# Routed experts of an MoE layer: three SBUF places per expert instead of two, waits counted in blocks, and fewer table look-ups

## The chip, the cores and the metric

The kernel runs on one core of one Trainium2 chip. The metric is the device time of one execution in microseconds (us), lower is better.

## What is computed

One layer of a diffusion backbone over 512 tokens of width 1024: three mixers, an output projection with a gated residual, then an MoE layer, a second gated residual and a final RMSNorm. Only the MoE is touched:

```python
scores = sigmoid(h @ w_router); eidx = top_k(grouped sel, 8)         # 64 experts, 8 for each of 512 tokens
for blk in blocks:                                                   # tokens sorted by expert
    xb  = h_pad[tok]                                                 # gather rows
    hid = silu(xb @ w_gate[e]) * (xb @ w_up[e])                      # 1024 -> 256
    acc = acc.at[tok].add((hid @ w_down[e]) * w[:, None])            # 256 -> 1024
shared = (silu(h @ ws_gate) * (h @ ws_up)) @ ws_down
x = x + gt2 * (shared + routed)
return rmsnorm(x, g_final)
```

## The kernel before

All matrix products take fp32 operands split into a high part (`..._hi`, fp32r, made by ScalarE) and a low part (`..._lo`, the rest, made by VectorE); each product is three matmuls (`mm3`: hi·hi, lo·hi, hi·lo). Abbreviations of the profile: PE is TensorE, ACT ScalarE, DVE VectorE, POOL GpSimd, SP the engine that issues the weight DMAs.

**Ahead of the loop** one block of code computes the router, the order of the tokens and a table, `blktab`, with a column for each block of 128 token slots: the expert of the block, whether the block begins a new expert, how many experts began so far, the place of its weights, and from which finished block on that place may be refilled. The shared expert runs here too; its result is copied to `shacc` (L1592). The residual stream `x1`, the gate `gt2` and `shacc` stay in SBUF for the last stage.

**The expert loop** works through the blocks, two to a loop round, the first six written out. An expert's weights come in three parts of 1 MB: part 0 is half of gate and up (two DMAs of 512 KB), part 1 the other half, part 2 is down (one DMA). Each lands in `wraw` (L1408, L1411), ACT makes `mhi` of it (L1684), DVE makes `mlo` over the raw data (L1741). A block that continues the expert of the block ahead of it loads and splits nothing. There are two places of three parts. The engines work in different iterations on a block. In iteration b:

- SP `load`: parts 0 and 1 of block b, then part 2 of block b-1. Each part waits for its own user: part 0 until the first half of gate/up of the last block that used the place is through, part 1 for gate/up, part 2 for down (`gu0_done, gu_done, dn_done`).
- PE: `turn_rows` of b (eight transposes of the gathered rows, L1792), `turn_hidden` of b-2 (two transposes, L1802), `gate_up` of b-1 (24 matmuls), `down` of b-2 (12 matmuls).
- ACT: `rows_hi` of b (`xT_hi`, L1701), `hidden_hi` of b-2 (`hT_hi`, L1709), `result` of b-3 (half of `ysb`, L1717), split of parts 0 and 1 of b, `silu` of b-1 (`msg`, L1692), split of part 2 of b-1.
- DVE: `rows_lo` of b, `hidden_lo` of b-2, the other half of `ysb` of b-3, low parts 0 and 1 of b, `hidden` of b-1 (`mhid`, L1749), low part 2 of b-1.
- POOL: gather of the rows of b, scatter of the results of b-4 to DRAM.

Each engine takes its instructions strictly in this written order, so a wait of one instruction holds all behind it. `dn_done` counts finished `down`s. Every `look` is a load of one table entry into a register (TENSOR_LOAD in the order of the program), and a part's load, split or product needs one to four of them.

**The last stage** reads the results back in eight parts of 2 MB (`yb`, three buffers), weights and adds them into `shacc` on DVE (L1921), with three of eight on PE (L1952), multiplies by `gt2`, adds `x1` and normalises.

Of the kernel before, what the change touches and what calls it, by code (L numbers as in the profile page):

```python
# [6 lines left out]
P = 128  # L7
D = 1024
# [107 lines left out]
def build(nc, x, c, ctx, c_ctx, w_mod, b_mod, g_norm1, g_norm2, w_in, na_rpb, w_branch_na, conv_w, w_branch_sc,  # L116
# [24 lines left out]
    with es:  # L141
# [1068 lines left out]
        h2_dram = dram("h2_dram", [SEQ, D])  # L1210
        with nc.Block() as block:
# [76 lines left out]
        blktab = at("blktab", [1, 6, P], 4, I32)  # L1288
        T_EXPERT, T_NEW, T_COUNT, T_FILLS, T_BEFORE, T_PLACE = range(6)
# [15 lines left out]
        def pk(name, shape, kb):  # L1305
# [27 lines left out]
        mhi = at("mhi", [P, 6, 2048], 104, R)  # L1333
        mlo = at("mlo", [P, 6, 2048], 152, R)
        wraw = at("wraw", [P, 6, 2048], 152)
# [12 lines left out]
        wland = [sem(f"expert_landed{i}") for i in range(6)]  # L1348
        mhi_done, mlo_done = ([sem(f"ex_{n}{pc}") for pc in range(3)] for n in ("hi", "lo"))
        (gu0_done, idx_done, idx_seen, xT_t, xT_hid, xT_lod,  # L1350
         gu_done, silud, mhidd, hT_t, hT_hid, hT_lod, dn_done, y_a, y_d, slot_done, xg_zero, place_free) = (sem(n) for n in (
             "ex_half_used idx_col idx_seen ex_xT ex_xT_hi ex_xT_lo "
             "ex_gate_up ex_silu ex_hid ex_hidT ex_hidT_hi ex_hidT_lo ex_down y_act y_dve slot_col ex_x_zero ex_place_free".split()))
# [37 lines left out]
        def load(sp, i, u, back, k, pc):  # L1391

            b, par, there = block_of(i, u, back, k)
            if not there:
                return
            new = look(sp, T_NEW, b, 2)
            for place in range(2):
                with sp.If(new == place + 1):
                    e, n, before = (look(sp, row, b, most) for row, most in ((T_EXPERT, NE - 1), (T_COUNT, NE), (T_BEFORE, NBLK)))
                    s = 3 * place + pc  # L1400
                    with sp.If(n > 2):

                        sp.wait_ge((gu0_done, gu_done, dn_done)[pc], before)
                        sp.sem_inc(place_free, 1)
                    if pc < 2:
                        for g, w in enumerate((w_exp_gate, w_exp_up)):
                            src = w[0][DS(e, 1)].rearrange("a (p c) f -> p (a c f)", p=P)[:, 4 * FF * pc:4 * FF * (pc + 1)]
                            sp.dma_start(wraw[:, s, 4 * FF * g:4 * FF * (g + 1)], src).then_inc(wland[s], 16)  # L1408
                    else:
                        src = w_exp_down[0][DS(e, 1)].rearrange("a (p c) n -> p (a c n)", p=P)  # L1410
                        sp.dma_start(wraw[:, s], src).then_inc(wland[s], 16)  # L1411
# [15 lines left out]
        with nc.Block() as block:  # L1427
            @block.sync
            def _(sp):
# [12 lines left out]
                for u in range(2):  # L1442
                    load(sp, 0, u, 0, None, 0)
                    load(sp, 0, u, 0, None, 1)
                    load(sp, 0, u, 1, None, 2)
# [29 lines left out]
            def _(dve):  # L1475
# [74 lines left out]
                dch(dve, dve.tensor_reduce(col(T_COUNT), isbegun[:, :], AX.X, ALU.add))  # L1550
                dve.tensor_scalar(col(T_BEFORE), late8[:, 1:2], 1.0, 0.0, ALU.subtract, ALU.max)
                dve.scalar_tensor_tensor(out=half[:, 1:2], in0=late8[:, 0:1], scalar=1.0, in1=iota[:, 0:1], op0=ALU.subtract, op1=ALU.is_equal)
                dch(dve, dve.tensor_scalar(half[:, 0:1], col(T_COUNT), 0.5, 0.75, ALU.mult, ALU.subtract))
                dch(dve, dve.tensor_scalar(half[:, 0:1], half[:, 0:1], ROUND, ROUND, ALU.add, ALU.subtract))
                dve.tensor_scalar(col(T_FILLS), half[:, 0:1], 1.0, None, ALU.add)
                dch(dve, dve.scalar_tensor_tensor(out=col(T_PLACE), in0=half[:, 0:1], scalar=-2.0, in1=col(T_COUNT), op0=ALU.mult, op1=ALU.add))
                dch(dve, dve.tensor_tensor(col(T_NEW), col(T_PLACE), half[:, 1:2], ALU.mult))
                dve.tensor_scalar(col(T_PLACE), col(T_PLACE), 1.0, None, ALU.subtract).then_inc(blk_done, 1)
                dve.wait_ge(blk_t, 1)
                dch(dve, dve.tensor_copy(blktab[0:1, 0:4, :], PS[0:1, B_CT, :].rearrange("p (r b) -> p r b", r=4)))  # L1560
                dve.tensor_copy(blktab[0:1, 4:6, :], PS[0:1, B_RK, 0:2 * P].rearrange("p (r b) -> p r b", r=2)).then_inc(tab_done, 1)
# [27 lines left out]
                for tile in CH[("down",)]["tiles"]:  # L1589
                    dve.wait_ge(tile_done, tile["n"] + 1)  # L1590
                    t, h = divmod(tile["t"], 2)
                    dve.tensor_copy(shacc[:, t, 512 * h:512 * h + 512], PS[:, tile["bank"], :]).then_inc(emptied["D"], 1)  # L1592

            @block.tensor
            def _(pe):
# [22 lines left out]
                for row in range(6):  # L1618
                    mm = pe.matmul(PS[0:1, B_CT if row < 4 else B_RK, row % 4 * P:(row % 4 + 1) * P], blkcol[:, row:row + 1], ident[:, :],
                                   start=True, stop=True)  # L1620
# [15 lines left out]
        with nc.Block() as block:  # L1636
            @block.sync
            def _(sp):
                def body(i, u, k):
                    load(sp, i, u, 0, k, 0)  # L1640
                    load(sp, i, u, 0, k, 1)
                    load(sp, i, u, 1, k, 2)
                steps(sp, body, 1, first=2)

            @block.gpsimd
            def _(pool):

                def scatter(i, u, k):
# [10 lines left out]
                    pool.wait_ge(y_d, b + 1)  # L1659
# [13 lines left out]
            def _(act):  # L1673
                def hi(i, u, back, k, pc):

                    b, par, there = block_of(i, u, back, k)
                    if not there:
                        return
                    new = look(act, T_NEW, b, 2)
                    for place in range(2):  # L1680
                        with act.If(new == place + 1):
                            s = 3 * place + pc
                            act.wait_ge(wland[s], look(act, T_FILLS, b, NE) * (32 if pc < 2 else 16))
                            act.activation(mhi[:, s, :], wraw[:, s], ACT.Copy).then_inc(mhi_done[pc], 1)  # L1684

# [25 lines left out]
                def result(i, u, k):  # L1711
                    b, par, there = block_of(i, u, 3, k)
                    if there:
# [3 lines left out]
                        act.activation(ysb[:, par, 0:512], PS[:, 4 + 2 * par, :], ACT.Copy).then_inc(y_a, 1)  # L1717
# [12 lines left out]
            def _(dve):  # L1730
                def lo(i, u, back, k, pc):

                    b, par, there = block_of(i, u, back, k)
                    if not there:
                        return
                    new = look(dve, T_NEW, b, 2)
                    for place in range(2):
                        with dve.If(new == place + 1):
                            s = 3 * place + pc
                            dve.wait_ge(mhi_done[pc], look(dve, T_COUNT, b, NE))  # L1740
                            dve.tensor_tensor(mlo[:, s, :], wraw[:, s, :], mhi[:, s, :].bitcast(F), ALU.subtract).then_inc(mlo_done[pc], 1)  # L1741

# [22 lines left out]
                def result(i, u, k):  # L1765
                    b, par, there = block_of(i, u, 3, k)
                    if there:
                        dve.wait_ge(dn_done, b + 1)
                        if some(b - 1):
                            dve.wait_ge(y_out[par], sent(i, u, 3))  # L1770
                        dve.tensor_copy(ysb[:, par, 512:], PS[:, 5 + 2 * par, :]).then_inc(y_d, 1)  # L1771

                def body(i, u, k):
# [10 lines left out]
            def _(pe):  # L1784
# [20 lines left out]
                def gate_up(i, u, k):  # L1805
                    b, par, there = block_of(i, u, 1, k)
                    if there:
                        count, place = look(pe, T_COUNT, b, NE), look(pe, T_PLACE, b, 1)
                        pe.wait_ge(xT_lod, b * 2 + 2)
                        for pc in range(2):  # L1810
                            pe.wait_ge(mlo_done[pc], count)
                            s = DS(place * 3 + pc, 1)
                            for c in range(4):
                                mm = mm3(pe, PS[:, par, :], xT_hi[:, par, 4 * pc + c], xT_lo[:, par, 4 * pc + c],
                                         mhi_gu[:, s, :, c, :], mlo_gu[:, s, :, c, :], pc == 0 and c == 0, pc == 1 and c == 3)
                            mm.then_inc(gu_done if pc else gu0_done, 1)

                def down(i, u, k):
                    b, par, there = block_of(i, u, 2, k)
                    if there:  # L1820
                        count, place = look(pe, T_COUNT, b, NE), look(pe, T_PLACE, b, 1)
                        pe.wait_ge(hT_lod, b + 1)
                        pe.wait_ge(mlo_done[2], count)
                        if some(b - 1):
                            pe.wait_ge(y_a, b - 1)
                            pe.wait_ge(y_d, b - 1)
                        s = DS(place * 3 + 2, 1)
# [6 lines left out]

# [171 lines left out]
```

## Time and profile before

| | us |
|---|---|
| median of 3 runs (1916.39 to 1926.83) | 1917.76 |
| the profiled execution | 1918.38 |
| its span, first to last instruction | 1916.4 |
| PE / DVE / ACT / POOL busy | 1644.7 / 1052.4 / 789.4 / 354.4 |
| expert loop, first to last transposed rows | 1074 to 1849 |

The span is cut by what runs in it: everything ahead of the expert loop, the loop, and the last stage. In the profile a row of a timeline gives start, duration, engine, line, operation, output and inputs, and in brackets the idle time ahead of it with what ended it. PE's matmul durations overlap; the distance between starts is the cost of one.

### The profile page before, as it was taken

To read this page: it belongs to the slowest core of one execution; us is meant where nothing else is said; L and a number is where in the kernel's file an instruction comes from. 1 tells how busy PE (TensorE), PEld (TensorE's weight loads), DVE (VectorE), ACT (ScalarE), POOL (GpSimd) and SP (SyncE) were. 2 spreads that over 40 slices of the span, in tenths; PEclk is the share of its full clock that TensorE was granted. 3 is DMA by queue.
4 is the path that set the end of the run, shared out by engine and by line. 5 is a ranking of instruction groups with operands and counts; after the bars stand their busy time and mean duration, and the time that the engine had idled before them with its cause. 6 is when DMAs were issued, how large, how long until landed. Compare 5 with 4: busy or idle time off the path is not lost. (4 is left out here: it accounts for less than half of the span.)

```text
span 1916.4 us, 31851 instructions
## 1 busy us (share of the span) xinstructions
PE 1644.7 (86%) x7656; PEld 1316.0 (69%) x7657; DVE 1052.4 (55%) x1287; ACT 789.4 (41%) x1008; POOL 354.4 (18%) x316
## 2 busy tenths in 40 slices
PE   3898999977889889999768799989988988899844
PEld 1787888844657768888557677777777766777631
DVE  2527852223654342243356666775766777667738
ACT  3315641234533222222121355665655666455600
POOL 1000000000000000000010234543444454434420
PEclk9898999977899989999889899998999999999977
DMA  8221112204232312323321567886777788767737
GB/s 332 83 66 29 35 53 66 88 28 154 80 98 96 110 45 90 108 88 109 143 73 59 169 210 249 296 294 229 254 279 261 269 293 294 258 237 236 246 129 286
DMA packets 118118, 312.56 MB, mean 163 GB/s; under 512 B 39542, under 2 KB 41854, under 8 KB 109344
## 3 DMA queue, kind: packets, MB, share of 16 engines
q1 hardware_dynamic: 97824, 276.28, 42.3%
q0 software_dynamic: 20224, 35.37, 5.3%
q8 instruction: 40, 0.66, 0.1%
q14 instruction: 30, 0.25, 0.0%
HBM read 309.47 MB, written 40.81 MB: 183 GB/s over the span
## 5 line engine op out<-in xcount | busy, mean ns | idle before, releaser
L1741 DVE TENSOR_TENSOR mlo<-wraw,mhi 128x2048 fp32r<-128x2048 f32 x156 | 356.0, 2291 | 154.7 <-ACT mhi L1684 153.7
L1684 ACT ACTIVATE mhi<-wraw 128x2048 fp32r<-128x2048 f32 x156 | 297.0, 1917 | 140.9 <-DMA wraw<-in_w_exp_up_dram 67.0
L226 DVE TENSOR_TENSOR wlo<-raw,whi 128x2048 fp32r<-128x2048 f32 x51 | 116.6, 2291 | 308.7 <-ACT whi L218 308.7
L231 PE MATMUL PS<-mhi,xT_hi 128*128 x544 | 232.2, 427 | 52.3 <-issue 29.6
L218 ACT ACTIVATE whi<-raw 128x2048 fp32r<-128x2048 f32 x51 | 97.5, 1913 | 369.6 <-PE PS L233 367.2
L233 PE MATMUL PS<-mlo,xT_hi 128*128 x544 | 224.6, 413 | 0.0
L232 PE MATMUL PS<-mhi,xT_lo 128*128 x544 | 223.7, 411 | 0.0
L1661 POOL DMA_INDIRECT y_dram<-ysb,slotcur x68 | 115.9, 1705 | 385.0 <-DVE ysb L1771 380.4
L231 PE MATMUL PS<-hT_hi,whi 128*128 128x512 f32 x416 | 164.6, 396 | 14.0 <-PEq L1024 6.1
L231 PEld LDWEIGHTS PS<-mhi,xT_hi 128*128 128x128 f32 x544 | 110.4, 203 | 82.0 <-issue 60.1
L232 PE MATMUL PS<-hT_hi,wlo 128*128 128x512 f32 x416 | 163.8, 394 | 0.0
L233 PE MATMUL PS<-hT_lo,whi 128*128 128x512 f32 x416 | 163.7, 393 | 0.0
L1424 POOL DMA_INDIRECT xg<-h_dram,idxcur x68 | 117.4, 1727 | 58.2 <-POOL idxcur L1421 58.2
L233 PEld LDWEIGHTS PS<-mlo,xT_hi 128*128 128x128 f32 x544 | 109.1, 200 | 25.2
L232 PEld LDWEIGHTS PS<-mhi,xT_lo 128*128 128x128 f32 x544 | 110.1, 202 | 22.3
L231 PE MATMUL PS<-mhi,hT_hi 128*128 x272 | 106.0, 390 | 1.1 <-DVE hT_lo L1763 1.1
L233 PE MATMUL PS<-mlo,hT_hi 128*128 x272 | 106.4, 391 | 0.0
L232 PE MATMUL PS<-mhi,hT_lo 128*128 x272 | 105.8, 389 | 0.0
L231 PEld LDWEIGHTS PS<-hT_hi,whi 128*128 128x128 f32 x416 | 79.5, 191 | 31.9 <-DVE wlo L226 6.5
L1701 ACT ACTIVATE xT_hi<-PS 128x512 fp32r<-128x512 f32 x136 | 73.4, 592 | 67.0 <-PE PS L1792 65.8
L1756 DVE TENSOR_TENSOR xT_lo<-PS,xT_hi 128x512 fp32r<-128x512 f32 x136 | 87.2, 683 | 14.5 <-ACT xT_hi L1701 14.5
L233 PEld LDWEIGHTS PS<-hT_lo,whi 128*128 128x128 f32 x416 | 79.2, 190 | 16.8
(354 smaller groups left out, 2955.9 us busy)
## 6 DMA issues: line engine op xcount, KB each, us to landing
wraw<-in_w_exp_gate_dram SPq DMA_DIRECT2D x104, 512.0 KB, 4.4
wraw<-in_w_exp_up_dram SPq DMA_DIRECT2D x104, 512.0 KB, 5.5
wraw<-in_w_exp_down_dram SPq DMA_DIRECT2D x52, 1024.0 KB, 5.4
raw<-in_w_in_dram SPq DMA_DIRECT2D x36, 1024.0 KB, 5.0
wmr<-in_w_mod_dram SPq DMA_DIRECT2D x32, 512.0 KB, 4.2
yb<-y_dram SPq DMA_DIRECT2D x8, 2048.0 KB, 10.2
wm<-in_w_mod_dram SPq DMA_DIRECT2D x8, 1024.0 KB, 14.8
raw<-in_w_branch_gla_dram SPq DMA_DIRECT2D x4, 1024.0 KB, 4.9
```

The lines of the kernel that those rows point to most:

```text
L218: act.activation(whi[:, i % NSPLIT], raw[:, i % NRAW], ACT.Copy).then_inc(hi_done, 1)
L226: dve.tensor_tensor(wlo[:, i % NSPLIT], raw[:, i % NRAW], whi[:, i % NSPLIT].bitcast(F), ALU.subtract)\
L231: pe.matmul(o, ahi, bhi, start=start, stop=False)
L232: pe.matmul(o, alo, bhi, start=False, stop=False)
L233: return pe.matmul(o, ahi, blo, start=False, stop=stop)
L1424: pool.indirect_dma_start(xg[:, par, :], None, h2_dram, bass.IndirectOffsetOnAxis(ap=idxcur[:, par:par + 1], axis=0), bounds_check=SEQ - 1 ...
L1661: pool.indirect_dma_start(y_dram, bass.IndirectOffsetOnAxis(ap=slotcur[:, par:par + 1], axis=0), ysb[:, par, :], None, bounds_check=SEQ * ...
L1684: act.activation(mhi[:, s, :], wraw[:, s], ACT.Copy).then_inc(mhi_done[pc], 1)
L1701: act.activation(xT_hi[:, par, 4 * h:4 * h + 4, :], PS[:, 2 + h, :], ACT.Copy).then_inc(xT_hid, 1)
L1741: dve.tensor_tensor(mlo[:, s, :], wraw[:, s, :], mhi[:, s, :].bitcast(F), ALU.subtract).then_inc(mlo_done[pc], 1)
L1756: dve.tensor_tensor(xT_lo[:, par, 4 * h:4 * h + 4, :], PS[:, 2 + h, :], xT_hi[:, par, 4 * h:4 * h + 4, :].bitcast(F), ALU.subtract).then_i ...
```

## The change

- `mhi`, `mlo` and `wraw` get nine parts, that is three places (`NPL = 3`). For that, `x1` and `shacc` have to go: DVE forms `x1 + gt2 * shared` where it copied the shared result, SP writes it to DRAM ahead of the loop, ACT waits for that write once (block 1), and the last stage reads it and `gt2` back.
- SP issues an expert's three parts in one go, after one wait: until `down` of every block ahead of the start of the expert two ago is through (`T_BEFORE`, now from `late8[2]`).
- ACT and DVE split part 0 of block b first in their iteration, ahead of `rows_hi`, `hidden_hi`, `rows_lo` and `hidden_lo`; part 1 behind these; part 2 of the same block b last. Both halves of `ysb` are ACT's.
- The split counters now count blocks: a block without new weights adds one itself, so PE waits for `b + 1`. PE, ACT, DVE and SP take their table entries once a block.

```diff
-                    e, n, before = (look(sp, row, b, most) for row, most in ((T_EXPERT, NE - 1), (T_COUNT, NE), (T_BEFORE, NBLK)))
-                    s = 3 * place + pc
-                    with sp.If(n > 2):
-
-                        sp.wait_ge((gu0_done, gu_done, dn_done)[pc], before)
+                    e, before = look(sp, T_EXPERT, b, NE - 1), look(sp, T_BEFORE, b, NBLK)
+                    with sp.If(before > 0):
+
+                        sp.wait_ge(dn_done, before)
                         sp.sem_inc(place_free, 1)
...
+                    for pc in range(3):
+                        s = 3 * place + pc
...
-                dve.tensor_scalar(col(T_BEFORE), late8[:, 1:2], 1.0, 0.0, ALU.subtract, ALU.max)
+                dve.tensor_scalar(col(T_BEFORE), late8[:, NPL - 1:NPL], 1.0, 0.0, ALU.subtract, ALU.max)
...
-                    dve.tensor_copy(shacc[:, t, 512 * h:512 * h + 512], PS[:, tile["bank"], :]).then_inc(emptied["D"], 1)
+                    half_cols = slice(512 * h, 512 * h + 512)
+                    dve.tensor_tensor(shacc[:, t, half_cols], PS[:, tile["bank"], :], gt2[:, half_cols], ALU.mult).then_inc(emptied["D"], 1)
+                    dve.wait_ge(emptied["D"], tile["nth"])
+                    dve.tensor_tensor(x1[:, t, half_cols], x1[:, t, half_cols], shacc[:, t, half_cols], ALU.add).then_inc(x1f, 1)
...
+                sp.wait_ge(x1f, 2 * TT)
+                sp.dma_start(x1_dram.rearrange("(t p) d -> p t d", p=P), x1[:, :, :]).then_inc(x1_out, 16)
...
                 def body(i, u, k):
+                    b, par, there = block_of(i, u, 0, k)
+                    if there:
+                        new, fills = look(act, T_NEW, b, NPL), look(act, T_FILLS, b, NE)
+                        if isinstance(b, int) and b == 1:
+                            act.wait_ge(x1_out, 16)
+                        hi(b, new, fills, 0)
                     rows_hi(i, u, k)
                     hidden_hi(i, u, k)
+                    if there:
+                        hi(b, new, fills, 1)
                     result(i, u, k)
-                    hi(i, u, 0, k, 0)
-                    hi(i, u, 0, k, 1)
                     silu(i, u, k)
-                    hi(i, u, 1, k, 2)
+                    if there:
+                        hi(b, new, fills, 2)
...
                 def body(i, u, k):
-                    rows_lo(i, u, k)
+                    b, par, there = block_of(i, u, 0, k)
+                    if there:
+                        new = look(dve, T_NEW, b, NPL)
+                        lo(b, new, 0)
+                    rows_lo(i, u, k)
                     hidden_lo(i, u, k)
-                    result(i, u, k)
-                    lo(i, u, 0, k, 0)
-                    lo(i, u, 0, k, 1)
+                    if there:
+                        lo(b, new, 1)
                     hidden(i, u, k)
-                    lo(i, u, 1, k, 2)
+                    if there:
+                        lo(b, new, 2)
...
+                        sp.dma_start(gt2[:, :], bass.AP(tensor=rows_dram.tensor, offset=3 * D, ap=[[0, P], [1, D]])).then_inc(gf_in, 16)
+                    if n == 1:
+                        sp.dma_start(xsh[:, :, :], x1_dram.rearrange("(t p) d -> p t d", p=P)).then_inc(xsh_in, 16)
```

On ScalarE, in one iteration of the loop before, the transposed rows and the hidden rows stand first and the split of part 0 follows them (`mhi<-wraw` is written once for each place, of which one is taken):

```order
L1701 ACTIVATE xT_hi<-PS 128x512 x2
L1709 ACTIVATE hT_hi<-PS 128x256
L1717 ACTIVATE ysb<-PS 128x512
L1385 TENSOR_LOAD blktab
L1385 ISA x2
L1681 COMPARE_AND_BRANCH
L1385 TENSOR_LOAD blktab
L1385 ISA x2
L1683 REGISTER_ALU
L1684 ACTIVATE mhi<-wraw 128x2048
```

On ScalarE, in the same place of the changed program, the two look-ups and the split of part 0 stand first:

```order
L1388 TENSOR_LOAD blktab
L1388 ISA x2
L1388 TENSOR_LOAD blktab
L1388 ISA x2
L1683 COMPARE_AND_BRANCH
L1685 REGISTER_ALU
L1686 ACTIVATE mhi<-wraw 128x2048
...
L1706 ACTIVATE xT_hi<-PS 128x512 x2
L1714 ACTIVATE hT_hi<-PS 128x256
```

The high part of the hidden rows of b-2 now stands behind the split of part 0 of b. VectorE's order is moved in the same way (`mlo`, then `xT_lo`, then `hT_lo`).

On SP, one part (here part 2) of one place in the loop before:

```order
L1398 COMPARE_AND_BRANCH
L1385 TENSOR_LOAD blktab
L1385 ISA x2
L1385 TENSOR_LOAD blktab
L1385 ISA x2
L1385 TENSOR_LOAD blktab
L1385 ISA x2
L1401 COMPARE_AND_BRANCH
L1401 UNCONDITIONAL_BRANCH
L1411 ISA
L1411 DMA wraw<-in_w_exp_down_dram 128x2048
```

On SP, all parts of one place in the changed program:

```order
L1401 COMPARE_AND_BRANCH
L1388 TENSOR_LOAD blktab
L1388 ISA x2
L1388 TENSOR_LOAD blktab
L1388 ISA x2
L1403 COMPARE_AND_BRANCH
L1403 UNCONDITIONAL_BRANCH
...
L1412 DMA wraw<-in_w_exp_gate_dram 128x1024
L1412 DMA wraw<-in_w_exp_up_dram 128x1024
L1415 DMA wraw<-in_w_exp_down_dram 128x2048
```

Three groups of look-ups, waits and issues became one. The wait sits in the branch row of L1403 (L1401 before), ahead of all five DMAs; SP has 169 look-ups in its whole program before and 57 now.

## Rows read from the trace of the kernel before

**Rows 1.** Page, groups of instructions: weight splits (busy, mean ns | idle before).

```profile
L1741 DVE TENSOR_TENSOR mlo<-wraw,mhi 128x2048 fp32r<-128x2048 f32 x156 | 356.0, 2291 | 154.7 <-ACT mhi L1684 153.7
L1684 ACT ACTIVATE mhi<-wraw 128x2048 fp32r<-128x2048 f32 x156 | 297.0, 1917 | 140.9 <-DMA wraw<-in_w_exp_up_dram 67.0
...
L1756 DVE TENSOR_TENSOR xT_lo<-PS,xT_hi 128x512 fp32r<-128x512 f32 x136 | 87.2, 683 | 14.5 <-ACT xT_hi L1701 14.5
```

**Rows 2.** Instructions of tile `xT_hi` on ACT, two a block (first and last start).

```profile
L1701 ACT ACTIVATE xT_hi<-PS x136: 575/593/602, 1075.5 to 1813.5; 128x512 fp32r<-128x512 f32 x136
```

**Rows 3.** A stretch of the last stage: busy us of PE, PEld, DVE, ACT, POOL; clock; DMA share; GB/s.

```profile
1856.00:1896.00 40.00, 25.52 (x42) 10.18 (x43) 36.18 (x36) 2.30 (x4) 9.82 (x14) 0.76 1.00 410
```

**Rows 4.** Timeline of ACT: the rows that open blocks 15, 22, 43, 52 to 55.

```profile
1222.62 1.09 ACT L1701 ACTIVATE xT_hi<-PS 128x512 fp32r<-128x512 f32 x2 [0.31 <-PE PS L1792]
...
1307.95 1.09 ACT L1701 ACTIVATE xT_hi<-PS 128x512 fp32r<-128x512 f32 x2 [0.20 <-PE PS L1792]
...
1538.20 1.07 ACT L1701 ACTIVATE xT_hi<-PS 128x512 fp32r<-128x512 f32 x2
...
1647.36 1.08 ACT L1701 ACTIVATE xT_hi<-PS 128x512 fp32r<-128x512 f32 x2
...
1660.45 1.09 ACT L1701 ACTIVATE xT_hi<-PS 128x512 fp32r<-128x512 f32 x2 [0.30 <-PE PS L1792]
...
1669.85 1.08 ACT L1701 ACTIVATE xT_hi<-PS 128x512 fp32r<-128x512 f32 x2 [3.30 <-PE PS L1792]
...
1680.73 1.09 ACT L1701 ACTIVATE xT_hi<-PS 128x512 fp32r<-128x512 f32 x2
```

**Rows 5.** Timeline of SP: ahead of the loop, and in it.

```profile
1046.78 0.37 SPq L1408 DMA_DIRECT2D wraw<-in_w_exp_gate_dram  x1
...
1058.40 0.34 SPq L1408 DMA_DIRECT2D wraw<-in_w_exp_gate_dram  x1
...
1544.61 0.34 SPq L1408 DMA_DIRECT2D wraw<-in_w_exp_gate_dram  x1
...
1556.45 0.34 SPq L1408 DMA_DIRECT2D wraw<-in_w_exp_gate_dram  x1
```

**Rows 6.** Page: DMA issues, KB each, median us to landing; and tile `wraw`.

```profile
wraw<-in_w_exp_gate_dram SPq DMA_DIRECT2D x104, 512.0 KB, 4.4
wraw<-in_w_exp_up_dram SPq DMA_DIRECT2D x104, 512.0 KB, 5.5
...
DMA to landing us min/median/max: 3.4/5.1/8.3
```

**Rows 7.** Timeline of PE and SP: first and last matmul of one `down`, and the issue behind it.

```profile
1117.36 0.39 PE L231 MATMUL PS<-mhi,hT_hi 128*128 x1
...
1119.85 0.40 PE L233 MATMUL PS<-mlo,hT_hi 128*128 x1
...
1120.49 0.34 SPq L1411 DMA_DIRECT2D wraw<-in_w_exp_down_dram  x1
```

**Rows 8.** All groups of instructions of the loop: the low part of the hidden rows.

```profile
L1763 DVE TENSOR_TENSOR hT_lo<-PS,hT_hi 128x256 fp32r<-128x256 f32 x68 | 28.2, 415 | 10.4 <-issue 7.9 <-ACT hT_hi L1709 2.5
```

**Rows 9.** Timeline of PE after a wait, and the stretch behind it.

```profile
1548.56 0.50 PE L1802 MATMUL PS<-ident,mhid 128*128 128x128 f32 x2 [2.14 <-DVE mhid L1749]
1550.42 0.54 PE L231 MATMUL PS<-mhi,xT_hi 128*128 x1 [1.36 <-issue]
...
1551.00:1554.00 3.00, 3.00 (x8) 2.32 (x8) 3.00 (x6) 1.84 (x1) 1.23 (x2) 0.50 0.99 333
```

**Rows 10.** Instructions of tile `shacc`: the copy of the shared result (ns min/median/max).

```profile
L1592 DVE COPY shacc<-PS x8: 691/692/692, 1063.0 to 1072.5; 128x512 f32<-128x512 f32 x8
```

**Rows 11.** Last stage, timelines: PE's waits for `yb`; DVE's first product of part 3.

```profile
1872.17 6.79 PE L1952 MATMUL PS<-yb,diag 128*128 128x512 f32 x12 [2.96 <-DMA yb<-y_dram]
1881.84 7.07 PE L1952 MATMUL PS<-yb,diag 128*128 128x512 f32 x12 [2.88 <-DMA yb<-y_dram]
...
1877.80 2.69 DVE L1921 SCALAR_TENSOR_TENSOR shacc<-yb,wk,shacc 128x1024 f32<-128x1024 f32 x2
```

More of the change, by code:

```diff
@@ L1284, in build @@
         tokidx = at("tokidx", [P, NBLK], 202.5, U32)
-        blktab = at("blktab", [1, 6, P], 4, I32)
-        T_EXPERT, T_NEW, T_COUNT, T_FILLS, T_BEFORE, T_PLACE = range(6)
+        blktab = at("blktab", [1, 5, P], 4, I32)
+        T_EXPERT, T_NEW, T_FILLS, T_BEFORE, T_SLOT = range(5)
+        NPL = 3
         blkcol = at("blkcol", [P, 8], 203.5)
@@ L1328, in build @@
         turn_banks = list(range(8))
-        mhi = at("mhi", [P, 6, 2048], 104, R)
-        mlo = at("mlo", [P, 6, 2048], 152, R)
-        wraw = at("wraw", [P, 6, 2048], 152)
+        mhi = at("mhi", [P, 3 * NPL, 2048], 52, R)
+        mlo = at("mlo", [P, 3 * NPL, 2048], 124, R)
+        wraw = at("wraw", [P, 3 * NPL, 2048], 124)
         mhi_gu, mlo_gu = (t[:, :, :].rearrange("p s (g c f) -> p s g c f", g=2, c=4) for t in (mhi, mlo))
@@ L1389, in sent, with load @@
             return i * 16 + ((u - back) // 2) * 16
-        def load(sp, i, u, back, k, pc):
-            b, par, there = block_of(i, u, back, k)
+        def load(sp, i, u, k):
+            b, par, there = block_of(i, u, 0, k)
             if not there:
                 return
-            new = look(sp, T_NEW, b, 2)
-            for place in range(2):
+            new = look(sp, T_NEW, b, NPL)
+            for place in range(NPL):
                 with sp.If(new == place + 1):
-                    e, n, before = (look(sp, row, b, most) for row, most in ((T_EXPERT, NE - 1), (T_COUNT, NE), (T_BEFORE, NBLK)))
-                    s = 3 * place + pc
-                    with sp.If(n > 2):
-                        sp.wait_ge((gu0_done, gu_done, dn_done)[pc], before)
+                    e, before = look(sp, T_EXPERT, b, NE - 1), look(sp, T_BEFORE, b, NBLK)
+                    with sp.If(before > 0):
+                        sp.wait_ge(dn_done, before)
                         sp.sem_inc(place_free, 1)
[L1405 to L1411, printed above, removed]
+                    for pc in range(3):
+                        s = 3 * place + pc
+                        if pc < 2:
+                            for g, w in enumerate((w_exp_gate, w_exp_up)):
+                                src = w[0][DS(e, 1)].rearrange("a (p c) f -> p (a c f)", p=P)[:, 4 * FF * pc:4 * FF * (pc + 1)]
+                                sp.dma_start(wraw[:, s, 4 * FF * g:4 * FF * (g + 1)], src).then_inc(wland[s], 16)
+                        else:
+                            src = w_exp_down[0][DS(e, 1)].rearrange("a (p c) n -> p (a c n)", p=P)
+                            sp.dma_start(wraw[:, s], src).then_inc(wland[s], 16)
         def gather(pool, i, u, k):
@@ L1554, in _ @@
[L1554 to L1558, printed above, removed]
+                dch(dve, dve.tensor_reduce(half[:, 0:1], isbegun[:, :], AX.X, ALU.add))
@@ L1617, in _ @@
                 pe.wait_ge(blk_done, 1)
-                for row in range(6):
+                for row in range(5):
                     mm = pe.matmul(PS[0:1, B_CT if row < 4 else B_RK, row % 4 * P:(row % 4 + 1) * P], blkcol[:, row:row + 1], ident[:, :],
@@ L1639, in body @@
                 def body(i, u, k):
[L1640 to L1643, printed above, removed]
+                    load(sp, i, u, k)
+                steps(sp, body, 0, first=2)
             @block.gpsimd
@@ L1673, in _, with hi @@
             def _(act):
[L1674 to L1680, printed above, removed]
+                def hi(b, new, fills, pc):
+                    for place in range(NPL):
                         with act.If(new == place + 1):
                             s = 3 * place + pc
-                            act.wait_ge(wland[s], look(act, T_FILLS, b, NE) * (32 if pc < 2 else 16))
+                            act.wait_ge(wland[s], fills * (32 if pc < 2 else 16))
                             act.activation(mhi[:, s, :], wraw[:, s], ACT.Copy).then_inc(mhi_done[pc], 1)
+                    with act.If(new == 0):
+                        act.wait_ge(mhi_done[pc], b)
+                        act.sem_inc(mhi_done[pc], 1)
                 def silu(i, u, k):
@@ L1730, in _, with lo @@
             def _(dve):
[L1731 to L1737, printed above, removed]
+                def lo(b, new, pc):
+                    for place in range(NPL):
                         with dve.If(new == place + 1):
                             s = 3 * place + pc
-                            dve.wait_ge(mhi_done[pc], look(dve, T_COUNT, b, NE))
+                            dve.wait_ge(mhi_done[pc], b + 1)
                             dve.tensor_tensor(mlo[:, s, :], wraw[:, s, :], mhi[:, s, :].bitcast(F), ALU.subtract).then_inc(mlo_done[pc], 1)
+                    with dve.If(new == 0):
+                        dve.wait_ge(mlo_done[pc], b)
+                        dve.sem_inc(mlo_done[pc], 1)
                 def hidden(i, u, k):
@@ L1803, in turn_hidden, with gate_up, down @@
                         mm.then_inc(hT_t, 1)
-                def gate_up(i, u, k):
+                def gate_up(i, u, k, slot, pc):
                     b, par, there = block_of(i, u, 1, k)
                     if there:
[L1808 to L1818, printed above, removed]
+                        if pc == 0:
+                            pe.wait_ge(xT_lod, b * 2 + 2)
+                        pe.wait_ge(mlo_done[pc], b + 1)
+                        s = DS(slot + pc, 1)
+                        for c in range(4):
+                            mm = mm3(pe, PS[:, par, :], xT_hi[:, par, 4 * pc + c], xT_lo[:, par, 4 * pc + c],
+                                     mhi_gu[:, s, :, c, :], mlo_gu[:, s, :, c, :], pc == 0 and c == 0, pc == 1 and c == 3)
+                        if pc:
+                            mm.then_inc(gu_done, 1)
+                def down(i, u, k, slot):
                     b, par, there = block_of(i, u, 2, k)
                     if there:
-                        count, place = look(pe, T_COUNT, b, NE), look(pe, T_PLACE, b, 1)
-                        pe.wait_ge(hT_lod, b + 1)
-                        pe.wait_ge(mlo_done[2], count)
+                        pe.wait_ge(mlo_done[2], b + 1)
                         if some(b - 1):
                             pe.wait_ge(y_a, b - 1)
-                            pe.wait_ge(y_d, b - 1)
-                        s = DS(place * 3 + 2, 1)
+                        pe.wait_ge(hT_lod, b + 1)
+                        s = DS(slot + 2, 1)
                         for c in range(2):
@@ L1833, in down, with slot_of @@
                         mm.then_inc(dn_done, 1)
+                def slot_of(i, u, back, k):
+                    b, par, there = block_of(i, u, back, k)
+                    return look(pe, T_SLOT, b, 3 * NPL - 3) if there else None
+                last_slot = [None]
                 def body(i, u, k):
+                    before = last_slot[0] if u and k is None else slot_of(i, u, 2, k)
+                    slot = last_slot[0] = slot_of(i, u, 1, k)
                     turn_rows(i, u, k)
                     turn_hidden(i, u, k)
-                    gate_up(i, u, k)
-                    down(i, u, k)
+                    gate_up(i, u, k, slot, 0)
+                    gate_up(i, u, k, slot, 1)
+                    down(i, u, k, before)
                 steps(pe, body, 3)
```

59 lines of the change are left out of this document (33 added, 26 removed).

## The prediction

> **What bounds the kernel now.** I read the page's groups first, to count the work: `mhi` and `mlo` are made 156 times, three parts of 52 experts [rows 1], and `xT_hi` 136 times, twice for each of 68 blocks, the first at 1075.5 and the last pair at 1813.0 us [rows 2]. So 16 blocks continue an expert. From first to last block the loop takes 737.5 us, 11.0 a block on average.
>
> Then I read ACT's timeline block by block. A pair of `xT_hi` opens a block; the splits between two pairs tell whether it is new: three for a new block behind a new one, two for a new one behind a repeat, one for a repeat behind a new one. That gives the repeats: blocks 2, 4, 6, 9, 12, 22, 24, 28, 33, 36, 40, 52, 54, 58, 60 and 67. Where repeats and new blocks alternate, a block costs what PE's own work costs: block 53 takes 1669.85 - 1660.45 = 9.40 us, and the even ones somewhat more, block 54 10.88 (a loop round begins there). In the long runs of new blocks it is more: seven (15 to 21) take 1307.95 - 1222.62 = 85.3 us, nine (43 to 51) 1647.36 - 1538.20 = 109.2 us, both 12.1 to 12.2 a block [rows 4].
>
> What sets those 12.1 us is SP. Ahead of the loop SP waits for nothing, and its four issues of a part 0 or 1 start between 1046.78 and 1058.40, 3.87 us apart: table look-ups and branches, as the two issues themselves take under a microsecond. In the run of new blocks the same pace is seen: from 1544.61 three parts further is 1556.45, 11.8 us [rows 5]. SP can't feed an expert faster than about 12 us, and PE then waits for `mhid`, which stands behind late splits on DVE [rows 9]. Bytes are not the limit: an expert is 3.15 MB, which at the 410 GB/s of the last stage [rows 3] takes 7.7 us.
>
> **The change in the loop.** It takes SP's pace away: three look-ups and five issues an expert. But it also moves when a load may start, and what stands behind it. I went through both.
>
> *When a load may start.* Before, part 0 of block b in a run of new blocks waited for the first half of `gate_up` of b-2, which PE does in the middle of iteration b-1. Now all parts wait for `down` of b-3, the last thing PE does in iteration b-1. The third place lets an expert be kept longer, but one wait on `down` for the whole expert gives that away: for parts 0 and 1 the release is about half an iteration later than before.
>
> *What stands behind it.* ACT now takes the split of part 0 of b first, and `hidden_hi` of b-2 is behind it; on DVE `hidden_lo` is behind low part 0 and `rows_lo`. `down` of b-2, in the same iteration b, needs `hidden_lo` of b-2. And `down` of b-2 is what releases the loads of b+1. So a closed ring has come about, once round for each new block:
>
> - last matmul of `down` to SP's issue: 1119.85 + 0.40 to 1120.49, 0.24 us [rows 7]
> - gate and, 0.43 later, up land: 0.43 + 5.5 = 5.93 [rows 6]
> - high part 0: 1.92; low part 0: 2.29 [rows 1]. `rows_hi` and `hidden_hi` run on ACT beside the latter
> - `rows_lo`, two of 0.68: 1.37 [rows 1]; `hidden_lo` 0.42 [rows 8]
> - `down`: from 1117.36 to 1119.85 and one more start, 2.7 [rows 7]
> - four hand-overs, together 0.2
>
> The sum is 15.1 us. Beside it lie PE's transposes and `gate_up` (9.4 less `down`, 6.7 us), so PE stands idle for some 5 us ahead of `down`; the loads of parts 1 and 2 (7.7 us of bytes in all); and the second result copy that ACT takes over.
>
> *How often.* A load has room of one iteration for each repeated block that the two experts ahead of it hold, since `T_BEFORE` is the start of the expert two ago. By the list of repeats, 25 new blocks have no room: 15 to 21, 27, 31, 32, 39, 43 to 51, 57, 63 to 66. 24 have one or two iterations, and the first three don't wait. The same 25 blocks took 295.1 us before, 11.8 a block: 194.5 for the two runs of rows 4, 100.6 for the other nine by the same view. **Ring: 25 x (15.1 - 11.8) = +82 us.**
>
> *The clock.* After PE stood idle for 2.14 and 1.36 us, the granted clock was 0.50 in the next stretch, 1.2 GHz instead of 2.4 [rows 9]; a low stretch lies behind many of the waits of before. Now an idle time of 5 us stands ahead of every `down` of the 25. At half clock its twelve matmuls would take 2.7 us more, if none of it is low, 0. I take 1.0, since a low stretch can begin in the idle time. **+25 us**, bounds 0 and 68.
>
> *The other blocks.* Blocks 2 to 66 less the 25 are 40, and took 425 us. With SP's pace gone and one or more iterations of room they should fall to PE's floor. By rows 4 that is 9.4 for odd and up to 10.9 for even ones; with 10.5 for 23 even and 9.4 for 17 odd ones it is 401. **-24 us**, bounds 0 and -40. PE's look-ups of `down` were hidden behind 24 matmuls, and the two ahead of `gate_up` are now ahead of the transposes: they cost the same there, so I book nothing for them; if they were all saved, it is the -40. DVE loses 0.68 a block and ACT gains 0.61; ACT's work for a new block is then 3 x 1.92 + 3.2 = 9.0, still under 9.4, so both at nothing (if ACT's look-ups and hand-overs show, 0.7 on 40 blocks is +28).
>
> **Start and end.** The shared result's copy, 0.69 [rows 10], becomes two instructions of about that length, eight times; PE delivers a tile each (1072.5 - 1063.0)/7 = 1.36, so DVE falls behind by 0.1 a tile and does one more: +1.5. The 2 MB store runs while ACT splits block 0; ACT waits for it ahead of block 1, and by 410 GB/s it is through within a few us: another +1.5, bounds 0 and 6. **+3.** In the last stage 2 MB of `x1` and 0.5 MB of `gt2` are put ahead of part 2 of `yb`, 2.6 MB at 410 GB/s [rows 3] = 6.4 us. Parts arrive 4.84 apart (1872.17 and 1881.84 are two of them), so part 3 was there at 1877.0 and DVE took it at 1877.80 [rows 11]: 0.8 of room. That leaves +5.6, less something for the first product that no longer reads `shacc`. **+5**, bounds 2 and 7.
>
> **Sum.** 82 + 25 - 24 + 3 + 5 = +91. The profiled execution took 1918.4, and the median of runs is 1917.8: I predict 2010.
>
> **A rule weighed.** The landing of a pair, 5.93 us, is the largest link of the ring [rows 6], a median over transfers that met others. The Trainium skill, "DMA: Bandwidth & Descriptors", section "Anatomy of one DMA", puts a transfer at about 2.0 us plus its bytes by 436 GB/s; it is fitted on the GpSimd path. By that the pair of 1.05 MB would be an estimated 4.4 us, the ring 13.6, and the kernel about 1972 us. The row is longer than that, and the sum above goes by the row. Whether a queue that is empty at the release lands as the page has it no row of before can show.
>
> **The rivals.**
>
> *Quick landing.* SP's queue is idle at the release and nothing competes; the quickest transfer took 3.4 us [rows 6]. Then the ring is 15.1 - 2.1 = 13.0, PE's idle time 3 us, and with half of the clock term it is 25 x 1.2 + 12 - 24 + 8 = +26, 1944. For it: the median is of a busy queue. Against: gather and scatter of a block start near the same moment.
>
> *SP was the bound and nothing takes its place* (the other side). If high part 0 found its data landed, all blocks would run at PE's floor, some 10.0 on average: 25 x (10.0 - 11.8) - 24 + 8 = -61, 1858. For it: SP's pace is plainly seen, and three places sound like a block more of time. Against: the wait on `down` of b-3. It decides where the ring falls under 12.2 us, which asks for a landing in 3 us, or for a release one iteration earlier than I read from the table.
>
> *Worse than the ring.* All `down`s at half clock and contention of the burst of five transfers with the gather, 1 us: 25 x 6.0 - 24 + 8 = +134, 2052.
>
> *The change does nothing measurable.* Only if the ring's loss and the gain of the other blocks cancel: ring near 12.4 us.
>
> **How the numbers follow.** The ring as summed (1960 to 2050) 0.70, quick landing (1925 to 1960) 0.12, worse 0.06, the other side 0.10, cancel 0.02. The range takes in the ring, half of the quick landing and the edge of the worse: 1942 to 2052. Between no change and either side I set 0.5%, 9.6 us, about what a measurement of this kernel can tell: slower 0.86, same 0.03, faster 0.11.
>
> **What would show it.** In runs 15 to 21 and 43 to 51, pairs of `xT_hi` 15 to 16.5 us apart, `mhi` of part 0 waiting for `wraw<-in_w_exp_up_dram`, PE waiting for `hT_lo` ahead of `down` for about 5 us, and SP waiting for PE at nearly every new block, its five issues within 2.5 us. Alternating blocks at 9.4 and 10.5. The last stage 5 us longer. Wrong would be: `mhi` of part 0 with no DMA wait in those runs (the release is earlier than I read it), or `hT_lo` in time.

## The result: 5.5% slower, as a ring of the loop closed

The changed kernel takes 2026.3 us (median of 4, 2023.3 to 2029.0) against 1919.2 (median of 4); the ratio is 1.055, 95% interval 1.052 to 1.059. The forecast was 2010, 1942 to 2052. The profiled execution has a span of 2021.5 us, 105.1 more than before.

First the page's groups, the lines that answer to [rows 1], and the waits of SP in the loop (us in total, times, longest):

```profile
L1750 DVE TENSOR_TENSOR mlo<-wraw,mhi 128x2048 fp32r<-128x2048 f32 x156 | 356.4, 2288 | 292.5 <-ACT mhi L1686 292.2
L1686 ACT ACTIVATE mhi<-wraw 128x2048 fp32r<-128x2048 f32 x156 | 299.1, 1920 | 279.7 <-DMA wraw<-in_w_exp_up_dram 223.0
L231 PE MATMUL PS<-mhi,hT_hi 128*128 x272 | 129.9, 478 | 154.5 <-ACT ysb L1723 94.3
...
wraw<-in_w_exp_gate_dram SPq DMA_DIRECT2D x104, 512.0 KB, 6.1
wraw<-in_w_exp_up_dram SPq DMA_DIRECT2D x104, 512.0 KB, 7.3
```

```profile
SPq L1406 <- PE PS L233: 521.8, 49, 16.2
```

The same splits, as long as before, but ACT now waits 223 us for gate and up to land (67.0 before), PE stands 154.5 us ahead of the first matmul of `down`, and SP waits for PE's `down` 521.8 us. Before, SP waited for the last matmul of a `gate_up` or a `down` for 71.5 us in all, 22 times: then it was late itself.

One round of the ring, block 17's release to the next, from the timelines of PE, SP, ACT and DVE:

```profile
1252.83 0.62 PE L233 MATMUL PS<-mlo,hT_hi 128*128 x1
1266.20 0.79 PE L231 MATMUL PS<-mhi,hT_hi 128*128 x1 [6.15 <-ACT ysb L1723]
...
1270.20 0.48 PE L231 MATMUL PS<-mhi,hT_hi 128*128 x1
1270.75 0.40 PE L233 MATMUL PS<-mlo,hT_hi 128*128 x1
```

```profile
1253.69 0.33 SPq L1412 DMA_DIRECT2D wraw<-in_w_exp_gate_dram  x1
1254.12 0.38 SPq L1412 DMA_DIRECT2D wraw<-in_w_exp_up_dram  x1
...
1255.73 0.66 SPq L1415 DMA_DIRECT2D wraw<-in_w_exp_down_dram  x1
1271.38 0.34 SPq L1412 DMA_DIRECT2D wraw<-in_w_exp_gate_dram  x1
```

```profile
1260.18 1.91 ACT L1686 ACTIVATE mhi<-wraw 128x2048 fp32r<-128x2048 f32 x1 [10.16 <-DMA wraw<-in_w_exp_up_dram]
1261.99 1.07 ACT L1706 ACTIVATE xT_hi<-PS 128x512 fp32r<-128x512 f32 x2
1262.95 0.39 ACT L1714 ACTIVATE hT_hi<-PS 128x256 fp32r<-128x256 f32 x1
```

```profile
1262.12 2.29 DVE L1750 TENSOR_TENSOR mlo<-wraw,mhi 128x2048 fp32r<-128x2048 f32 x1 [9.67 <-ACT mhi L1686]
1264.33 1.28 DVE L1768 TENSOR_TENSOR xT_lo<-PS,xT_hi 128x512 fp32r<-128x512 f32 x2
1265.53 0.41 DVE L1775 TENSOR_TENSOR hT_lo<-PS,hT_hi 128x256 fp32r<-128x256 f32 x1
```

`down` ends at 1253.45, SP issues at 1253.69, the high split starts at 1260.18, low split, `xT_lo` and `hT_lo` follow without a gap until 1265.94, `down` starts at 1266.20 and ends at 1271.15, SP issues again at 1271.38: 17.7 us. (The row names `ysb` as PE's releaser; `hT_lo` ended last.) A first part of `down` runs with starts 0.43 apart, the end with 0.23. The stretch of this `down`, as in [rows 3] with the granted clock third from the end:

```profile
1266.20:1271.15 4.95, 4.95 (x14) 3.95 (x15) 4.47 (x3) 1.98 (x2) 3.71 (x2) 0.58 0.01 1
```

Over the 25 such `down`s the granted clock is 0.59 on average; in the 40 other rounds it is 1.00.

All 25 blocks named in the prediction are such rounds, 16.8 to 19.0 us from end to end of `down`, and none of the 40 others is (10.6 at most). Their means: release to issue 0.23, issue to the high split 6.48, from there to `down` 6.02, `down` 4.89, in all 17.63 us.

| from end to end of `down` | before | after | difference | predicted |
|---|---|---|---|---|
| the 25 blocks | 296.0 | 440.8 | +144.8 | +82 and +25 |
| the 40 others | 426.1 | 379.7 | -46.4 | -24 |
| span's start to the first `down`'s end | 1100.4 | 1102.3 | +1.8 | +3 |
| last `down`'s end to the span's end | 69.5 | 75.1 | +5.7 | +5 |

The rounds run from the end of one `down` to the end of the next; that of a block of the 25 is the round which its release begins. The lines add to +105.9; the two last rounds, left out, took 0.8 less.

The last stage, DVE's timeline, answers to [rows 11]:

```profile
1969.45 4.06 DVE L1943 SCALAR_TENSOR_TENSOR shacc<-yb,wk,shacc 128x1024 f32<-128x1024 f32 x3 [5.13 <-DMA yb<-y_dram]
1974.37 1.22 DVE L1958 TENSOR_TENSOR shacc<-shacc,PS 128x1024 f32<-128x1024 f32 x1 [0.86 <-DMA xsh<-x_dram]
...
1979.17 0.75 DVE L1946 TENSOR_SCALAR shacc<-yb,wk 128x1024 f32<-128x1024 f32 x1 [1.06 <-DMA yb<-y_dram]
...
1984.02 2.67 DVE L1943 SCALAR_TENSOR_TENSOR shacc<-yb,wk,shacc 128x1024 f32<-128x1024 f32 x2 [2.64 <-DMA yb<-y_dram]
```

DVE now waits for `x1` and for parts 1 to 3, behind which the 2.6 MB more were put.

### The profile page after: what moved, and what is told of

It is laid out like the page before. It is cut to its first block and busy times, and to the rows that moved or that the text cites. A ratio compares the mean times of both kernels' runs of the same rounds, so it can differ in the third digit from the quotient of the medians.

```text
span 2021.5 us, 27981 instructions
## 1 busy us (share of the span) xinstructions
PE 1660.5 (82%) x7654; PEld 1325.1 (66%) x7655; DVE 1012.4 (50%) x1228; ACT 813.2 (40%) x1076; POOL 341.1 (17%) x316
## 5 line engine op out<-in xcount | busy, mean ns | idle before, releaser
L231 PE MATMUL PS<-mhi,hT_hi 128*128 x272 | 129.9, 478 | 154.5 <-ACT ysb L1723 94.3
L231 PE MATMUL PS<-mhi,xT_hi 128*128 x544 | 219.8, 404 | 0.0
L233 PE MATMUL PS<-mlo,xT_hi 128*128 x544 | 213.5, 392 | 0.0
L232 PE MATMUL PS<-mhi,xT_lo 128*128 x544 | 212.7, 391 | 0.0
L231 PEld LDWEIGHTS PS<-mhi,hT_hi 128*128 128x128 f32 x272 | 62.6, 230 | 178.6 <-issue 165.1
L232 PE MATMUL PS<-mhi,hT_lo 128*128 x272 | 124.0, 456 | 0.0
L233 PE MATMUL PS<-mlo,hT_hi 128*128 x272 | 122.5, 450 | 0.0
L231 PEld LDWEIGHTS PS<-mhi,xT_hi 128*128 128x128 f32 x544 | 103.5, 190 | 19.1
L1428 POOL DMA_INDIRECT xg<-h_dram,idxcur x68 | 95.8, 1409 | 58.1 <-POOL idxcur L1425 58.1
L232 PEld LDWEIGHTS PS<-hT_hi,wlo 128*128 128x128 f32 x416 | 79.8, 192 | 16.6
```

Source lines behind the costliest of these rows:

```text
L231: pe.matmul(o, ahi, bhi, start=start, stop=False)
L232: pe.matmul(o, alo, bhi, start=False, stop=False)
L233: return pe.matmul(o, ahi, blo, start=False, stop=stop)
L1428: pool.indirect_dma_start(xg[:, par, :], None, h2_dram, bass.IndirectOffsetOnAxis(ap=idxcur[:, par:par + 1], axis=0), bounds_check=SEQ - 1 ...
```

## The experiments

All ratios are to the kernel before, run on the same chip. "The 25" and "the others" are the blocks of the table.

**Order undone.** ACT and DVE split part 0 behind the hidden rows again. On ACT (DVE's edit is the same with `lo`):

```diff
-                        hi(b, new, fills, 0)
                     rows_hi(i, u, k)
                     hidden_hi(i, u, k)
                     if there:
+                        hi(b, new, fills, 0)
                         hi(b, new, fills, 1)
```

> The changed kernel with one thing undone: ACT and DVE split part 0 of block b behind the hidden rows of b-2, not ahead of them; places, release and look-ups stay. Theory (the ring: down of b-2 waits for a split of data that down of b-3 released): the 25 blocks without room fall from 17.2 us to about 10, the high part of the hidden rows no longer waits for a DMA, the kernel takes 1845 to 1870. Rival (the one late release and the burst of five transfers are the cost by themselves, since gate_up waits for the same late data): these blocks stay at 14 us or more, the kernel at 1940 or more.

Measured: 1916.4, ratio 0.998 (0.996 to 1.000). The ring of one iteration is gone (the 25 take 301.0, 12.0 each), but both theories missed: it is between them. The 25 alternate between 9.3 and 14.6 to 18.4 us. PE's and DVE's timelines of a long one:

```profile
1249.57 0.70 PE L1810 MATMUL PS<-ident,mhid 128*128 128x128 f32 x2 [3.27 <-DVE mhid L1761]
```

```profile
1244.22 2.29 DVE L1750 TENSOR_TENSOR mlo<-wraw,mhi 128x2048 fp32r<-128x2048 f32 x1 [5.38 <-ACT mhi L1686]
1246.81 2.29 DVE L1750 TENSOR_TENSOR mlo<-wraw,mhi 128x2048 fp32r<-128x2048 f32 x1 [0.30 <-ACT mhi L1686]
1249.02 0.42 DVE L1761 TENSOR_TENSOR mhid<-PS,msg 128x256 f32<-128x256 f32 x1
```

`mhid` stands behind the two late splits, and `turn_hidden`, `gate_up` and `down` of the next iteration behind `mhid`. That is not the only wait left. In the whole program PE also waits for the gathered rows:

```profile
PE PS L1800 <- DMA xg<-h_dram,idxcur: 26.0, 15, 3.4
```

In the rounds of the 25, `mhid` holds PE for 27.0 us and the gathered rows for 14.5; six of the ten long rounds have both.

**Release by part.** The changed order kept; parts 0 and 1 wait for `gate_up` of the place's last user.

```diff
-                    with sp.If(before > 0):
-
-                        sp.wait_ge(dn_done, before)
-                        sp.sem_inc(place_free, 1)
                     for pc in range(3):
                         s = 3 * place + pc
+                        if pc != 1:
+                            with sp.If(before > 0):
+
+                                sp.wait_ge((gu_done, None, dn_done)[pc], before)
+                                sp.sem_inc(place_free, 1)
```

> The changed kernel with its order kept, but parts 0 and 1 of an expert wait for gate_up of the place's last user instead of its down; part 2 waits for down as before. Theory (ring): gate_up of b-3 is through one iteration and more ahead of down of b-3, so part 0 has landed when its split comes up although it stands first; the ring is open, the 25 blocks fall to about 10 us, the kernel takes 1840 to 1870. Rival (the order by itself costs, whatever the release): they stay above 13 us, the kernel above 1920.

Measured: 1840.5, ratio 0.958 (0.956 to 0.961). The 25 take 258.8, 10.4 each. The order costs next to nothing when the data is there: ring, as the theory has it, and 186 us below the changed kernel by nothing but what SP waits for.

**Both.** The order undone and the release by part.

> Both edits together. Theory: either alone opens the ring, so both together bring little more than the better one, 1835 to 1865, below the kernel before as well (1918), since SP's look-ups are fewer. Rival: if two costs of their own add, it is lower than the better one by about as much as the other had gained.

Measured: 1837.6, ratio 0.957 (0.954 to 0.960). The order alone had brought 110 us, the release 186, both 189: they don't add, as two cuts of the same ring would not.

**Order on DVE alone.**

> The changed kernel, order moved on DVE alone: rows_lo and hidden_lo ahead of low part 0; ACT still splits part 0 first. Theory (ring): the links low part 0 (2.29), then rows_lo (1.37) are replaced by rows_hi (1.07) and the second rows_lo (0.68), which shortens each of 25 rounds by 1.9 us: -47, 1979, with 15.3 us for a block. Rival (the late load and nothing behind it sets the pace): no change beyond 10 us.

Measured: 2009.7, 17 us below the changed kernel and ratio 1.046 (1.042 to 1.049). The expected 1979 was missed by 31. The link from the high split to `down` fell from 6.02 to 4.31 us, 1.7 where 1.9 was expected, and a round from 17.63 to 16.28, 1.35: the landing took 6.69 instead of 6.48 and `down` 5.05 instead of 4.89. The 25 gained 34 us. The others lost 19 (379.7 to 398.2), which I had not expected: in them PE waits for the gathered rows for 17.5 us, 4.3 in the changed kernel; why the rows come later the runs don't show. So the link that was shortened shows in the ring, less 0.4 us, and the total alone would have misled.

**Fewer look-ups in the kernel before.** Parts 0 and 1 share one set, and the count is not read. The calls (inside `load` each part keeps its wait, and the guard `n > 2` becomes `before > 0`):

```diff
-                    load(sp, i, u, 0, k, 0)
-                    load(sp, i, u, 0, k, 1)
-                    load(sp, i, u, 1, k, 2)
+                    load(sp, i, u, 0, k, (0, 1))
+                    load(sp, i, u, 1, k, (2,))
```

> The kernel before with nothing but SP's look-ups made fewer: parts 0 and 1 of a block share one set of three, part 2 has one set of three, where each part had four. Places, waits and orders stay. Theory (SP's pace of 3.9 us a part bounded the runs of new blocks before): SP's time for an expert falls from 11.8 to some 7 us, the runs of new blocks from 12.1 to about 10.5, the kernel to 1860 to 1885. Rival (bytes or DVE bounded them): within 10 us of the kernel before.

Measured: 1875.4, ratio 0.976 (0.974 to 0.979). SP waits for `gate_up` or `down` 259.9 us instead of 71.5, the 25 take 267.8 (10.7 each) instead of 296.0, the others 413.2 instead of 426.1. SP's pace did bound the runs of new blocks; the look-ups are one good part of the change.

**The round trip of `x1` alone**, in the kernel before.

> The kernel before with the round trip of x1 alone: x1 + gt2 * shared on DVE ahead of the loop, the store, ACT's wait ahead of block 1, and x1 and gt2 read back in the last stage; two places and the loop as before. Theory: +3 ahead of the loop and in its first blocks, +5 in the last stage, together +8 (4 to 13). Rival (it is hidden): below +3.

Measured: 1923.5, ratio 1.0025 (1.001 to 1.004), so +5; the span grew by 5.8. Within the bounds given, below the +8 taken; the interval, +2 to +8, reaches past them on the low side.

**`silu` and `hidden` ahead of the splits**, on top of the order undone.

> e1_order with silu of b-1 on ACT and hidden of b-1 on DVE also put ahead of the splits of b; the late release stays. Reading of e1_order: its blocks without room alternate 9.3 and 16 us, since mhid of b-1 stands behind the late parts 0 and 1 of b, PE's turn_hidden needs it, and gate_up and down of the next iteration stand behind that: a ring over two iterations. If so, the two take 21 instead of 24.1 us, the kernel is at 1865 to 1890. Rival (the release itself is too late for gate_up): e1_order within 10 us, 1906 to 1926.

Measured: 1970.9, ratio 1.028 (1.025 to 1.030): slower, a miss. PE's waits for `mhid` are gone, but another has grown, from the 26.0 us above. PE's waits for the gathered rows:

```profile
PE PS L1799 <- DMA xg<-h_dram,idxcur: 79.9, 45, 4.1
```

`result` of b-3 now stood behind `silu` and two splits, the scatter behind `result`, and the next gather behind the scatter on POOL. So `result` was put ahead of `silu`:

```diff
+                    result(i, u, k)
                     silu(i, u, k)
                     if there:
                         hi(b, new, fills, 0)
                         hi(b, new, fills, 1)
-                    result(i, u, k)
```

> e7_silu with result of b-3 put ahead of silu of b-1 on ACT. Reading of e7_silu: mhid is in time, but result, the scatter behind it and the gather behind that on POOL came to stand behind silu and two splits, and PE waited 45 times for the gathered rows. If so, that wait goes and the kernel is at 1870 to 1900, below e1_order. Rival (the late release alone holds it): it stays at 1910 or more.

Measured: 1895.4, ratio 0.988 (0.983 to 0.992). The wait for gathered rows is 0.3 us, that for `mhid` is gone, the 25 take 272.3, 10.9 each, 13.0 at most. So the ring over two iterations opened though the release stayed late. It is 21 us below the order undone; as both waits went at once, `mhid` and the gathered rows are not told apart.

**Work for PE in its idle time.** Eight fp32 matmuls on the changed kernel, ahead of `down`'s wait; they also lengthen all other blocks.

> The changed kernel with eight fp32 matmuls of 384 columns on PE ahead of each down's wait for the hidden rows, some 3.6 us of work, into the bank that down then begins anew; PE stands idle for 2.4 instead of 6 us in a ring. Theory (idle time costs the clock of down): down takes 2.9 us instead of 4.9 in the 25 blocks without room, each falls from 17.6 to about 15.6; the other blocks gain up to 3.6 us, so the kernel as a whole is slower, 2060 to 2130. Rival (down is slow for another reason, such as its operands just written): down stays near 4.9 us.

Measured: 2198.8 in one run. The filler took 5.3 us, not 3.6, which the total shows. PE's timeline of one `down`, and its stretch:

```profile
1323.66 5.32 PE L1834 MATMUL PS<-tri,ident 128*128 128x384 f32 x16
1329.79 0.49 PE L231 MATMUL PS<-mhi,hT_hi 128*128 x1 [0.80 <-DVE hT_lo L1775]
...
1332.39 0.39 PE L233 MATMUL PS<-mlo,hT_hi 128*128 x1
...
1329.79:1332.80 3.01, 2.99 (x12) 2.17 (x12) 3.01 (x3) 2.09 (x3) 2.10 (x2) 1.00 0.00 0
```

`down` of the 25 takes 3.07 us on average instead of 4.89, at a granted clock of 0.99 instead of 0.59, and their round 15.86 instead of 17.63. The same matmuls on the same data, and here too `down` starts behind an `hT_lo` just written, so the rival is out: the slow `down` was the clock, at its lower level of 1.2 GHz for most of it. The filler gave back 1.8 us a round.

**The best order**: both edits, and `result` ahead of the splits.

> e3_both with result of b-3 on ACT ahead of part 0 of b, so that scatter and the next gather leave earlier. PE's waits for gathered rows (17.9 us in e3_both) should go: 1820 to 1835. Rival: the splits and mhid come 1.2 us later and take it back, 1835 to 1845.

Measured: 1821.3, ratio 0.948 (0.944 to 0.952), the fastest of all; 102 us below the kernel before, 205 below the changed one. The loop's busy times:

```profile
1080.00:1750.00 670.00, 648.39 (x3122) 543.49 (x3121) 479.12 (x428) 465.76 (x564) 398.57 (x268) 0.98 0.80 286
```

PE is busy for 648 of 670 us at a granted clock of 0.98; the 25 take 9.5 us each, as the others do. The waits for gathered rows are gone. PE's own work is the floor of the loop now.

**Two places in that version** (`NPL = 2`).

> e10_best with two places instead of three, all else kept (part 2 then waits for down of b-2). Theory: a load of part 2 for a new block behind new blocks can start only when down of b-2 is through, at the end of iteration b; its split, which ACT takes last in iteration b, holds the rows and hidden rows of the next iteration, and down of b-1 stands behind them: a ring of 0.24 + 6 (landing) + 1.9 (split) + 1.6 (rows_hi, hidden_hi) + 1.1 (second rows_lo, hidden_lo) + 2.9 to 4.9 (down) = 13.7 to 15.7 us for these blocks, the kernel at 1930 to 1980. Rival (the third place earned nothing, look-ups and orders did): 1821 to 1850.

Measured: 2075.6, ratio 1.082 (1.076 to 1.088). ACT's longest wait in it:

```profile
ACT mhi L1687 <- DMA wraw<-in_w_exp_down_dram: 260.4, 35, 9.8
```

The ring closes again, through part 2, and the 25 take 16.8 us each: above the 13.7 to 15.7 given, since the low part 2 stands on DVE ahead of `xT_lo` as well: from the high split to `down` it is 6.0 us in 20 of the 25, where the sum has 4.6. Other blocks are caught too (448.2 for the 40). In this version, which splits all three parts of b in iteration b, the third place is worth 254 us. It is not worth that over the loop before, which splits part 2 an iteration later: with two places and fewer look-ups that one takes 1875, 54 above the best.

## Why the prediction was right

*What bounded the kernel before*, SP's look-ups in the runs of new blocks: right, shown by the fewer look-ups alone.

*The release and the ring.* Right in its place, in the list of 25 blocks and in its links: 6.02 us from the high split to `down` against 6.2 in the sum. Release by part, and order undone, each took this ring away. Pairs of `xT_hi` in the two long runs are 16.3 to 18.8 us apart, where 15 to 16.5 were said.

*The landing*, a link of 5.93 us taken from a busy queue, measured 6.48: mis-sized by 14 us over 25 rounds. The rule weighed, the Trainium skill's "DMA: Bandwidth & Descriptors", section "Anatomy of one DMA", fitted on the GpSimd path, gave an estimated 4.4 us; the trace does not agree, as the shortest of the 25 is 5.7. Quick landing as a rival fell with it. Why it is longer than the median of before, the trace does not settle: five transfers leave within 2.5 us, and gathers and scatters share the DMA engines.

*The clock term* was the largest mis-size of a loss. `down` had 2.7 us in the ring and 1.0 for the clock, 3.7 in all, and took 4.89: 30 us too little over 25 rounds. At full clock it takes 2.89, so the clock cost 2.0 us a round, +50 where +25 was taken; the filler gave back +45 of it. I placed the low stretch largely in the idle time; at a mean of 0.59 it lay on the greater part of `down`. It was inside its bounds of 0 and 68.

*The other blocks*: -24 taken, -46.4 measured, 9.5 us each. The step that failed is that the look-ups ahead of `gate_up` cost the same ahead of the transposes: the rounds of even blocks, held at 10.5 in my sum, fell from 11.3 to 9.4. PE's idle time ahead of `gate_up` in the loop before (1080 to 1940 us):

```profile
PE PS L231 <- issue: 29.6, 25, 1.8
PE PS L231 <- DVE xT_lo L1756: 20.9, 14, 2.1
```

Of this, 28.3 us lay in the 40 rounds, mostly 1.4 at a time under either name; in 11 of the 14 of the second kind `xT_lo` had ended 0.1 to 0.8 us before, and the two look-ups stand there in the program. After the change it is gone, and none has come ahead of the transposes. With fewer look-ups on SP alone 27.7 us of it stayed, so it was not SP's feed. 6.9 us of waits for `mhid` went too, and the granted clock of these rounds rose from 0.98 to 1.00. No run takes PE's look-ups away alone. The result lies a little beyond the bound of -40 where all of them are saved.

*Start and end*, +8 taken, +7.5 in the profile of the changed kernel, +5 with the round trip alone in the kernel before. The +3 of the start is not shown by one profile: in the changed kernel and the eight versions of it with three places, all with the same code ahead of the loop, the first split of weights starts anywhere from 1070.4 to 1082.2 us.

So `down` with its clock came out 30 us above my terms and the landing 14, the other links 5 below, and the other blocks 22 below; the sum missed by 16 of 2026. The mechanism of the ring was right, but that the number came so near is partly luck, as two errors of opposite sign met.

## What to carry to other kernels

When buffers are added, ask for each one in which iteration the last user lets it go and what on the consumer's side stands behind its next load: a release at the end of an iteration and a wait at the start of the next make a ring, and one more place does not open it where the same change sets the release later. Sum the ring link by link, with TensorE's work behind its idle time at the lower clock. Where a wait is moved, list what stands behind it on its own engine and on the queue that it feeds; with `silu` ahead of the splits the gain was more than given back by the next wait in line.

## What the runs showed of the hardware

The granted clock falls with the waits of the ring: after 6.1 us of idle time on average twelve matmuls took 4.9 us at a granted clock of 0.59, with the filler ahead of it and 0.85 us of idle time 3.07 at 0.99. In the round shown the low stretch ran from 1263.55 to 1270.38 us: it began in the idle time and took in 4.2 us of `down`.

Look-ups of a table cost SP time. Ahead of the loop, where SP waits for nothing, four parts were issued 3.87 us apart on average [rows 5]. With one set of look-ups for two parts the second part's issue came 1.20 us behind the first, where it had been 4.12. In the loop before this pace made 11.8 us an expert, while the DMAs moved 248 GB/s (1080 to 1850 us); in the best version they moved 286.

A first product without an addend (128x1024, fp32) took 0.75 us on DVE where the one with it took 1.28.
